# One mixer of a three-block model: decays to ScalarE, weight remainders to VectorE, norm and output projection later

### What does this kernel compute?

```python
def ssd_chunked(x, dt, a, bm, cm):      # chunks of 128 tokens, 8 groups of 4 heads
    ...
    la = (dt * a).reshape(bsz, nc, c, SSM_GROUPS, SSM_HPG).transpose(0, 3, 4, 1, 2)
    a_cum = jnp.cumsum(la, axis=-1)
    ...
    lmat = jnp.exp(jnp.where(lower, a_cum[..., :, None] - a_cum[..., None, :], -jnp.inf))
    cb = jnp.einsum('bclgn,bcsgn->bgcls', cc, bc)
    y_diag = jnp.einsum('bgjcls,bcsgjp->bclgjp', cb[:, :, None] * lmat, xd)
    ...

def mamba2_mixer(u, w_in, conv_w, conv_b, dt_bias, a_log, d_skip, norm_w, w_out):
    z, xbc, dt_raw = jnp.split(u @ w_in, [D_INNER, D_INNER + CONV_DIM], axis=-1)
    xbc = jax.nn.silu(dwconv_centred(xbc, conv_w, conv_b))      # 5 taps
    ...
    y = (ssd_chunked(xs, dt_fw, a[0], bm, cm)
         + flip(ssd_chunked(flip(xs), flip(dt_bw), a[1], flip(bm), flip(cm)))
         + xs * d_skip.reshape(SSM_GROUPS, SSM_HPG, 1))
    y = y.reshape(bsz, seq, D_INNER) * jax.nn.silu(z)
    y = group_rmsnorm(y, norm_w, SSM_GROUPS)
    return y @ w_out
```

### What does the change do?

It does four things in the second mixer. The decay matrices are made on ACT: `relu(bias - in)` for each direction and chunk (eight activations of 128x128), then one exponential of both directions; the subtractions and the select on DVE go, and DVE weights each direction from its own matrix. The remainders `w_lo` of this mixer's slots are made on DVE in place of POOL. The middle tap of the convolution goes from DVE to ACT. In a turn the order becomes z, then norm of the group before, then the next group's x, B and C, then the output projection of the group before; the weight plan follows that order.

```diff
@@ weight_plan
         plan.append((("m_z", g), DT, [(*b, g * 256, 256)]))
+        if g + 1 < GROUPS:
+            plan += m_proj(g + 1)
         if g > 0:
             plan.append((("m_out", g - 1), 2, [("b_w_out", 0, (g - 1) * 256, 0, D)]))
-        if g + 1 < GROUPS:
-            plan += m_proj(g + 1)
@@ which slots' remainders are on VectorE
-VECTOR_SLOTS = range(0, 24)
+def by_vector(K, s):
+    dt, last = K.slot_of(("m_dt",)), K.slot_of(("m_out", GROUPS - 1))
+    return s < 24 or dt + LEAD < s <= last
@@ Kernel
+    def slot_of(self, key):
+        return self.places[key]
@@ mamba_groups
     for g in range(GROUPS):
         gens = [project_z(g)]
+        if g + 1 < GROUPS:
+            gens.append(project(g + 1))
         if g > 0:
             gens.append(out(g - 1))
-        if g + 1 < GROUPS:
-            gens.append(project(g + 1))
         in_order(MAMBA_ORDER, s=ssd(g), p=chain(*gens))
-    run(finish(GROUPS - 1))
+    gate(GROUPS - 1)
+    norm(GROUPS - 1)
     run(out(GROUPS - 1))
@@ mamba_tensor
-    def finish(g):
+    def gate(g):
         K.give(("my", g, 0), ("my", g, 1))
-        yield
+
+    def norm(g):
         squares_tensor(K, pe, ("m", g), 2, 256)
 
     def project_z(g):
...
         yield
         K.give(("mz", g, 0), ("mz", g, 1))
+        if g:
+            norm(g - 1)
@@ mamba_vector
     def conv(key, tile, dst):
         bank, tap = K.bank(key), [K.column("conv_w", i * 32 + tile) for i in range(5)]
-        ve.wait_ge(*K.filled(key))
-        step(ts(dst, bank, tap[2], K.column("conv_b", tile), MUL, ADD))
+        ve.wait_ge(*K.at("m_middle_tap", key))
...
+            if c0 == 0:
+                weights_vector(K, ve, key)
...
-        def decays(j):
-            n = 4 * g + j
-            (E, W), ce = M["pair"][n % 2], M["decayed"][n % 3]
...
-            tt(chunked(E), chunked(ce[:, 0, :]), column_of(j, 0), SUB)
-            tt(chunked(W), chunked(ce[:, 1, :]), column_of(j, 1), SUB).then_inc(*K.inc("m_diff", (n, 0)))
-            ve.wait_ge(*K.at("m_diff", (n, 0)))
-            ve.e.copy_predicated(chunked(E), K.levels[:, len(SUB_LEVELS):, :].to_broadcast([P, NT, P]),
-                                 chunked(W)).then_inc(*K.inc("m_diff", (n, 1)))
...
-            step(tt(W, E, cbs[0][:, :], MUL))
-            tt(E, E, cbs[1][:, :], MUL).then_inc(*K.inc("m_weighted", n))
+            tt(pair[:, 0, :], pair[:, 0, :], cbs[0][:, :], MUL)
+            tt(pair[:, 1, :], pair[:, 1, :], cbs[1][:, :], MUL).then_inc(*K.inc("m_weighted", n))
...
     def project_z(g):
-        before = finish(g - 1) if g else iter(())
-        next(before, None)
-        yield
-        next(before, None)
-        yield
-        yield
+        if g:
+            gate(g - 1)
+        yield
+        weights_vector(K, ve, ("m_z", g))
+        yield
+        yield
+        if g:
+            norm(g - 1)
 
     def out(g):
         held = ()
+        weights_vector(K, ve, ("m_out", g))
@@ mamba_scalar
+    def middle(key, tile, dst):
+        ac.wait_ge(*K.filled(key))
+        act(dst, K.bank(key), ACT.Identity, scale=K.column("conv_w", 2 * 32 + tile),
+            bias=K.column("conv_b", tile)).then_inc(*K.inc("m_middle_tap", key))
...
             if held:
-                silu(*held)
-            held = (name, dst)
-            yield
-        silu(*held)
+                if g >= 2:
+                    ac.wait_ge(*K.at("split_lo", (("m", g - 2), 1)))
+                middle(*held[-1])
+            if len(held) > 1:
+                silu(*held[-2])
+            held.append((name, tile, dst))
+            yield
+        middle(*held[3])
+        silu(*held[2])
+        silu(*held[3])
         yield
@@ mamba_scalar, decays of a head
             ac.wait_ge(K.sem(f"m_sums{n % 3}_loaded"), 16 * (n // 3 + 1))
-            ac.wait_ge(*K.at("m_diff", (n, 0)))
...
+            for d in range(2):
+                for k in range(NT):
+                    sl, col = slice(k * P, (k + 1) * P), row[d] + j
+                    m = act(pair[:, d, sl], ce[:, d, sl], ACT.Relu, scale=-1.0, bias=M["tok"][:, 1, k, col:col + 1])
+            m.then_inc(*K.inc("m_fall", n))
+            ac.wait_ge(*K.at("m_fall", n))
+            act(pair, pair, ACT.Exp, scale=-1.0).then_inc(*K.inc("m_exp", n))
             act(ce, ce, ACT.Exp).then_inc(*K.inc("m_decayed_exp", n))
-            ac.wait_ge(*K.at("m_diff", (n, 1)))
-            act(E, E, ACT.Exp).then_inc(*K.inc("m_exp", n))
```

More of the change, by code:

```diff
@@ L320, in __init__ @@
         self.plan = weight_plan()
+        self.places = {slot[0]: s for s, slot in enumerate(self.plan)}
         self.cols, n_cols = column_plan()
@@ L490, in weights_pool @@
         K.n_ahead["po"] = s + 1
-        if s not in VECTOR_SLOTS:
+        if not by_vector(K, s):
             weights_low(K, po, s)
@@ L498, in weights_vector @@
         K.n_ahead["ve"] = s + 1
-        if s in VECTOR_SLOTS:
+        if by_vector(K, s):
             weights_low(K, ve, s)
@@ L504, in weights_low @@
     n, b, st = K.slot_size(s), s % N_SPLIT, s % N_STAGE
-    name = "weights_lo_ve" if s in VECTOR_SLOTS else "weights_lo"
+    name = "weights_lo_ve" if by_vector(K, s) else "weights_lo"
     q.wait_ge(*K.at("weights_hi", s))
@@ L511, in weights_split @@
 def weights_split(K, s):
-    return K.at("weights_lo_ve" if s in VECTOR_SLOTS else "weights_lo", s)
+    return K.at("weights_lo_ve" if by_vector(K, s) else "weights_lo", s)
 def feature(K, pe, key, w, c, X, tags, width=P, n=T, c0=0, held=False):
@@ L1446, in mamba_tensors @@
     M["cbs"] = [s("cb_f", [P, T]), s("cb_b", [P, T])]
-    M["pair"] = [(s(f"E{i}", [P, T])[:, :], s(f"W{i}", [P, T])[:, :]) for i in range(2)]
+    M["pair"] = [s(f"EW{i}", [P, 2, T])[:, :, :] for i in range(2)]
     M["decayed"] = [s(f"decayed{i}", [P, 2, T])[:, :, :] for i in range(3)]
@@ L1452, in mamba_tensors, with mamba_groups @@
     K.rows_dram = K.nc.dram_tensor("running_sums", (N_DT, T), F32, kind="Internal").ap()
-def mamba_groups(first, ssd, project_z, out, project, finish):
+def mamba_groups(first, ssd, project_z, out, project, gate, norm):
     run(first)
@@ L1555, in outputs @@
             n = 4 * g + j
-            (E, W), ce, key = M["pair"][n % 2], M["decayed"][n % 3], ("my", g, j // 2)
+            pair, ce, key = M["pair"][n % 2], M["decayed"][n % 3], ("my", g, j // 2)
             if j % 2 == 0:
@@ L1569, in outputs @@
                 sl = slice(k * P, (k + 1) * P)
-                mm(y[rows, sl], xd[0][:, k, hc], W[:, sl], start=True, stop=False)
-                m = mm(y[rows, sl], xd[1][:, k, hc], E[:, sl], start=False, stop=False)
+                mm(y[rows, sl], xd[0][:, k, hc], pair[:, 0, sl], start=True, stop=False)
+                m = mm(y[rows, sl], xd[1][:, k, hc], pair[:, 1, sl], start=False, stop=False)
                 if k > 0:
@@ L1615, in out @@
         K.give(("mout", g, DT - 2), ("mout", g, DT - 1))
-    mamba_groups(first, ssd, project_z, out, project, finish)
+    mamba_groups(first, ssd, project_z, out, project, gate, norm)
     K.leave(pe, "pe", "mamba")
@@ L1624, in mamba_vector @@
     acum, tok, H, xd, cbs = (M[n] for n in ("acum", "tok", "H", "xd", "cbs"))
-    dt_tok, ac_tok, dec_tok = (tok[:, i, :, :] for i in range(3))
+    dt_tok = tok[:, 0, :, :]
     def step(m):
@@ L1649, in project @@
                                               (sd["x"][:, 0, :], sd["x"][:, 1, :], sd["B"][:, :], sd["C"][:, :])):
+            if c0 == 0:
+                weights_vector(K, ve, key)
             if held:
-                if g >= 2:
-                    ve.wait_ge(*K.at("split_lo", (("m", g - 2), 1)))
                 conv(*held)
@@ L1657, in project @@
         yield
+    K.n_used["ve"] = K.slot_of(("m_dt",))
+    weights_vector(K, ve, ("m_dt",))
     first = project(0)
@@ L1726, in heads @@
             return t.rearrange("p c (h q) -> p c h q", h=4)
-        def column_of(j, d):
-            return ac_tok[:, :, row[d] + j:row[d] + j + 1].to_broadcast([P, NT, P])
-        def decays(j):
-            n = 4 * g + j
-            (E, W), ce = M["pair"][n % 2], M["decayed"][n % 3]
[L1734 to L1738, removed]
-            tt(chunked(E), chunked(ce[:, 0, :]), column_of(j, 0), SUB)
-            tt(chunked(W), chunked(ce[:, 1, :]), column_of(j, 1), SUB).then_inc(*K.inc("m_diff", (n, 0)))
-            ve.wait_ge(*K.at("m_diff", (n, 0)))
-            ve.e.copy_predicated(chunked(E), K.levels[:, len(SUB_LEVELS):, :].to_broadcast([P, NT, P]),
-                                 chunked(W)).then_inc(*K.inc("m_diff", (n, 1)))
         for d in range(2):
             which = GLA_SIDES[d]
-            if d == 1:
-                decays(0)
             yield
@@ L1769, in weighted @@
             n = 4 * g + j
-            E, W = M["pair"][n % 2]
+            pair = M["pair"][n % 2]
             ve.wait_ge(*K.at("m_exp", n))
             ve.wait_ge(*K.emptied(("mcb", g)))
-            step(tt(W, E, cbs[0][:, :], MUL))
-            tt(E, E, cbs[1][:, :], MUL).then_inc(*K.inc("m_weighted", n))
```

(36 more changed lines are left out.)

### What did one profiled run look like?

The page is one execution under the profiler, slowest core; times in us unless marked ns, Lnnn a source line. Parts: engine busy times, 40 slices in busy tenths (PEclk is TensorE's granted clock), DMA queues, the critical chain, the costliest instruction groups (busy, mean ns, idle before and its releaser), DMA issues.

```text
span 4063.0 us, 40509 instructions
## 1 busy us (share of the span) xinstructions
PE 3594.5 (88%) x16514; PEld 2876.2 (71%) x16514; DVE 2243.3 (55%) x3212; ACT 1379.0 (34%) x1834; POOL 1210.1 (30%) x361
## 2 busy tenths in 40 slices
PE   5888699996898997999899989998598888999998
PEld 4777578884777776888676777786476556777886
DVE  4777643337898987775575236543526885233113
ACT  3555432223333333222335233223432332333222
POOL 0000034442443542444223434443131001343442
PEclk9999799997999998999899999998798998999999
DMA  3111022222222321333210224322120001222221
GB/s 115 52 52 44 25 77 94 103 86 69 83 83 73 99 88 68 129 134 111 71 50 32 86 101 154 133 100 84 53 87 17 17 27 42 104 94 83 93 94 62
DMA packets 56376, 322.16 MB, mean 79 GB/s; under 512 B 5584, under 2 KB 7808, under 8 KB 21248
## 3 DMA queue, kind: packets, MB, share of 16 engines
q1 hardware_dynamic: 56192, 319.57, 22.1%
HBM read 315.22 MB, written 4.34 MB: 79 GB/s over the span
## 4 chain that ended last, share of the span: by engine, by line
PE 67%; DVE 22%; ACT 6%; issue 3%; DMA 1%; DVEq 0%; POOL 0%; SPq 0%; ACTq 0%
PE banks L528 10%; PE banks L530 10%; PE banks L529 10%; PE banks L549 9%; PE banks L550 9%; PE banks L551 9%; DVE c_acc L2993 3%; ACT work L300 2%; DVE work L617 2%; DVE ff_mod_sums L1228 1%; ACT gla_ex L300 1%; DVE work L696 1%; ACT w_hi L300 1%; DVE m_xs L1792 1%; PE banks L2878 1%
## 5 line engine op out<-in xcount | busy, mean ns | idle before, releaser
L507 POOL TENSOR_TENSOR w_lo<-stage,w_hi 128x2048 fp32r<-128x2048 f32 (+2 forms) x243 | 1070.8, 4407 | 2420.2 <-ACT w_hi L300 2420.2
L549 PE MATMUL banks<-u_hi,w_hi 128*128 128x512 f32 x1712 | 676.4, 395 | 40.8 <-DVE u_lo L585 34.9
L550 PE MATMUL banks<-u_lo,w_hi 128*128 128x512 f32 x1712 | 671.9, 392 | 0.0
L551 PE MATMUL banks<-u_hi,w_lo 128*128 128x512 f32 x1712 | 671.1, 392 | 0.0
L300 ACT ACTIVATE w_hi<-stage 128x2048 fp32r<-128x2048 f32 (+2 forms) x267 | 485.2, 1819 | 491.8 <-PE banks L530 356.8
L528 PE MATMUL banks<-u_hi,w_hi 128*128 128x512 f32 (+1 forms) x1176 | 473.9, 403 | 9.3 <-DVE u_lo L585 6.5
L529 PE MATMUL banks<-u_lo,w_hi 128*128 128x512 f32 (+1 forms) x1176 | 463.8, 394 | 0.0
L530 PE MATMUL banks<-u_hi,w_lo 128*128 128x512 f32 (+1 forms) x1176 | 463.2, 394 | 0.0
L549 PEld LDWEIGHTS banks<-u_hi,w_hi 128*128 128x128 f32 x1712 | 325.0, 190 | 118.3 <-issue 51.1
L551 PEld LDWEIGHTS banks<-u_hi,w_lo 128*128 128x128 f32 x1712 | 324.7, 190 | 68.6
L550 PEld LDWEIGHTS banks<-u_lo,w_hi 128*128 128x128 f32 x1712 | 325.1, 190 | 67.9 <-issue 0.8
(11 more groups left out here) (393 smaller groups left out, 5996.2 us busy)
## 6 DMA issues: line engine op xcount, KB each, us to landing
stage<-weights SPq DMA_DIRECT2D x247, 1024.0 KB, 4.8
m_decayed<-running_sums SPq DMA_DIRECT2D x32, 512.0 KB, 5.3
ff_mod_w<-mod_weights SPq DMA_DIRECT2D x13, 1024.0 KB, 6.4
ffn_mod_w<-mod_weights SPq DMA_DIRECT2D x11, 1024.0 KB, 6.9
stage<-weights SPq DMA_DIRECT2D x10, 256.0 KB, 3.1
stage<-weights SPq DMA_DIRECT2D x8, 288.0 KB, 3.1
x<-x_t SPq DMA_DIRECT2D x1, 2048.0 KB, 8.9
x_saved<-x SPq DMA_DIRECT2D x1, 2048.0 KB, 6.2
```

The lines of the kernel that those rows point to most:

```text
L507: q.e.tensor_tensor(K.w_lo[:, b, 0:n], K.stage[:, st, 0:n], K.w_hi[:, b, 0:n].bitcast(F32), SUB).then_inc(*K.inc(name, s))
L549: pe.e.matmul(dst[j], hi, X.hi[:, k, :], start=k == 0, stop=False)
L550: pe.e.matmul(dst[j], hi, X.lo[:, k, :], start=False, stop=False)
L551: m = pe.e.matmul(dst[j], lo, X.hi[:, k, :], start=False, stop=k == w.kt - 1)
```

### How long did it take before?

| | before |
|---|---|
| time, median of 3 runs | 4067.15 us (4065.21 to 4067.20) |
| profiled execution | 4064.33 us, span 4063.0 us |
| busy, share of span | PE 88%, DVE 55%, ACT 34%, POOL 30% |
| granted TensorE clock, mean | 0.943 of full |
| chain that ended last, by engine | PE 67%, DVE 22%, ACT 6%, issue 3% |

### What was predicted before the run?

VectorE was taken to bound the mixer's turns, inflated by GpSimd's remainders; 39 us over seven turns plus 12 us for setup and first turn made 51 us won, so 4016 us, range 3994 to 4048 us.

### What happened to the run time?

The edit saved 1.1% of the run time.

The changed kernel takes 4019.16 us (median of 4 runs, 4018.45 to 4020.17) against 4066.18 us (median of 4): ratio 0.9885, 95% interval 0.9868 to 0.9902, 47.0 us faster. The profiled executions have spans of 4018.3 and 4063.0 us. The mixer's repeating turn came down from 74.5 us (mean of six) to 68.0 us.

The account below looks back on a forecast made before the run.

Parts of the forecast that it names:

- the reason given for the gain: Second mixer's turns: VectorE, busy 67.3 of 74.0 us and held up by GpSimd's remainders, falls to about 52.5 us.
- VectorE bounds the mixer's turns: Mixer's repeating turn: VectorE, busy 67.3 of 74.0 us, sets its length; after the change TensorE becomes the bound.
- The 13.1 us a turn: VectorE's weighting and select: stalls beside GpSimd's remainders, 4 x 2.16 us and 4 x 1.13 us, go.
- VectorE's own sum: VectorE's busy time in a turn: stalls, decays and middle taps out, remainders in, from 67.3 to about 52.5 us.
- Remainders at 2.29 us each: Weight remainders moved from GpSimd to VectorE: four a turn add 9.2 us; VectorE still has slack.
- 5.5 us of TensorE's idle time: Mixer's turn: 5.5 of TensorE's 7.5 idle us go, 39 us over seven turns.
- Setup and first turn: Before the seven repeating turns: an estimated 12 us gain, as they show the same long VectorE operations.
- The way to slower: Heads' weights wait for eight ScalarE activations at 0.68 us: 3.4 us more, at all 32 heads 109 us, 4125 us.

### Why was the prediction right, and where its reasons were wrong?

The forecast was 4016 us (3994 to 4048), faster; measured were 4019.16 us. That it came within 4 us is in part luck: the reason given for the gain fell, and errors in its parts cancelled. The main cause of the gain is a pair: the decays moved to ScalarE together with the later norm and output projection. With these two (and the convolution's middle taps on ScalarE) and the remainders left on GpSimd the kernel took 4006.93 us, 59 us below before. The order alone took 4126.20 us, decays and taps alone 4063.45 us. Moving the remainders to VectorE gave 12 us back, which leaves the 47 us measured.

- "VectorE bounds the mixer's turns" was the step that failed. It was busy for 67 of 74 us, but with decays and taps alone moved to ScalarE it was busy for 53 us and the turn stayed 74 us. (With the remainders alone moved to VectorE it was 59 us and 74 us; but there it stood another 10.6 us for ScalarE's rounded weights, so that run doesn't settle it.) What the trace shows as the bound is a chain through in-order programs: the gate (a product with silu of z) on VectorE, its squares on ScalarE, their sum on TensorE, then on VectorE the norm, the states (`m_H`) and the first head's weighting. TensorE stood still for 7.0 us a turn, 3.0 us of it before the sum of squares and 3.7 us before the first head. Some pieces of the chain that ended last, in one turn of the kernel before (start, length, engine, output, line):

```profile
1215.56 4.27 DVE m_xs L1792
1220.53 1.14 PE banks L629 x2
...
1226.72 1.36 DVE m_y_lo L585 x2
...
1237.29 1.22 DVE m_xd_b L1766
```

- Why the pair, and neither alone. The new order puts silu of z and the squares behind the exponentials of the first two heads in ScalarE's program. With the order alone VectorE still makes the decays, those exponentials wait for it (11.9 and 6.7 us in one turn), and TensorE waits 14.3 us for the squares: 4126.20 us. With the decays and taps alone the old order keeps both old waits of TensorE, 3.0 us before the squares and 4.3 us before the first head: 4063.45 us. With both nothing on ScalarE there waits for VectorE, TensorE's wait before the squares is 1.4 us, and before the first head, ahead of which it now does projections of z and x, it doesn't wait. Putting the decays alone back into the whole change brought 13.7 us of the wait before the squares a turn and 4115.89 us.
- The 13.1 us a turn (13.2 by the rows) by which VectorE's weighting and select were lengthened beside GpSimd's remainders, and which the sum took out of VectorE, are real: the weighting fell from 2.84 to 0.69 us, the select from 1.82 to 0.75 us, when the remainders alone moved. VectorE's own sum came out, 52.5 us forecast and 50.9 measured. The Trainium skill ("SBUF — State Buffer", Who interferes with whom) says that a VectorE instruction with two SBUF inputs contends with a GpSimd instruction that reads SBUF. The trace agrees: in the kernel before a weighting that took 0.69 us elsewhere took 4.98 us beside a remainder. As a gain of this change they were wrong: with the new order and the decays on ScalarE TensorE has no wait more for them (1.4 us before the squares with them and without). In the old order they did count: once the decays had gone, moving the remainders won 22 us (4063.45 against 4041.58 us).
- Remainders at 2.29 us each, 9.2 us a turn, were taken as harmless work on an engine with slack. The work was 9.7 us; the harm was the wait. A remainder needs the half of the weights that ScalarE rounds, and VectorE stood 7.0 us for one in each turn, with the last head's weighting behind it; TensorE then waited 2.2 us. With the remainders back on GpSimd that wait was gone and the turn was 65.0 instead of 68.0 us (the other 0.8 us lies in TensorE's modelled busy time).
- The size per turn was near because two errors cancelled. Forecast were 5.5 us of TensorE's idle time; measured were 3.4 us of idle time (7.0 to 3.6) and 3.0 us of shorter busy time (67.5 to 64.4), as the granted clock rose to 1.00, its 2.4 GHz level, from 0.95 to 0.98. The clock was not in the sum at all. It goes with the waits: in six turns of the kernel before it fell behind ten of the twelve waits for the squares and the first head (behind the 3.0 us wait that ended at 1220.5 us it was 0.50, its 1.2 GHz level, from 1222 to 1225 us, and a matmul of 0.39 us took 0.63 us) and was 1.00 elsewhere; behind the waits of 1.4 and 2.2 us of the changed kernel it stayed at 1.00 in five turns.
- Setup and first turn were put at 12 us. Their share was 7.8 us: the first group's masked product of C and B (`m_cb_f`) came at 992.8 instead of 997.8 us, and the first turn took 61.3 instead of 64.1 us. The seven turns behind won 40.5 us, 39 were forecast.
- The way to slower, eight small activations in a row exposed at every head, didn't happen. They were priced at 0.68 us each; the eight take 2.43 us together, 0.30 us each, and without the remainders on VectorE TensorE waits for no head. The Trainium skill ("ScalarE: Activation LUTs", What ACT_TABLE_LOAD costs) gives 280 ns plus 0.833 ns an element for an activation with a per-partition bias, which for 128 elements makes an estimate of 387 ns. The trace agrees, with 388 ns for one.

Open: what the middle taps are worth by themselves was not tried. The mixer ended 48.3 us earlier in the trace (1592.2 to 1544.0 us) and the spans differ by 44.7 us; the last 766 us of the changed kernel, common code, ran with a clock of 0.94 against 0.95 in the last 763 us of the other. Why is open.

### What carries over to other kernels?

An engine that is busy for 90% of a stretch isn't its bound for that; ask what TensorE stood waiting for, and follow that result back through each engine's program order. Before moving a step later in an order, list what stands ahead of it in every engine's program and which other engine that waits for: the same new order cost 61 us with the decays on VectorE and won 57 us with them on ScalarE (4063.45 to 4006.93 us). Count a wait of TensorE with the slower matmuls behind it: here shorter waits won 3.4 us a turn by themselves and 3.0 us by the clock. Work moved to an engine with slack brings its waits along, and what stands behind it in program order pays for them.

### What did the hardware show that was not expected?

Not every VectorE instruction is held up by GpSimd. With decays and taps alone on ScalarE, a product of two SBUF tensors began inside one GpSimd remainder, ended 0.5 us behind it and took 5.10 us instead of 0.68 us, while four convolution taps, which read a PSUM bank and one SBUF tensor, lay inside another and took 3.11 us, as they do without it (3.10 us). DVE and then POOL in that kernel's timeline:

```profile
1250.12 5.10 DVE L1762 TENSOR_TENSOR m_EW<-m_EW,m_cb_b 128x512 f32<-128x512 f32 x1
...
1264.16 3.11 DVE L1646 SCALAR_TENSOR_TENSOR m_xs<-banks,vec,m_xs 128x510 f32<-128x510 f32 x4 [4.13 <-ACT m_xs L300]
```

```profile
1249.61 5.07 POOL L513 TENSOR_TENSOR w_lo<-stage,w_hi 128x2048 fp32r<-128x2048 f32 x1
...
1263.54 4.61 POOL L513 TENSOR_TENSOR w_lo<-stage,w_hi 128x2048 fp32r<-128x2048 f32 x1 [6.06 <-ACT w_hi L300]
```
